# Sparse-attention decoder layer on 8 cores: the next head's query projection, block choice and mask loads sit at other places of the head loop, and the first head's loads at another place of the load program

## The edit

The q projection's second half for the next head runs as two matmuls a unit in units 6 to 13 (before: one a unit in units 6 to 21). Its block scores come at unit 18 (27), the choice on VectorE at units 20, 24 and 28 (30, 33, 36), the transpose at unit 34 and the copy at unit 36 (both after the loop). SyncE then stores the choice and issues three mask loads before it hands round the inverted sums of half 0 (before: after them and after the turn of half 1's sums); the other five masks come before the hand round of half 1's (before: after). The inversion of half 0's sums moves from unit 34 to behind the loop. For head 0, K, the bias, the choice and three masks are issued before the last store of V (before: after it).

```diff
--- before.py
+++ after.py
@@ -389,6 +389,20 @@
 
         def sp_program(h):
             e = Engine(h)
+            def load_kt(hd):
+                h.dma_start(out=kt_sb[hd % 2], in_=kT_d[hd]).then_inc(l_kt[hd % 2].handle, l_kt[hd % 2].up(hd, by=16))
+
+            def load_vh(hd):
+                h.dma_start(out=vh_sb[hd % 2], in_=v_d[hd]).then_inc(l_vh[hd % 2].handle, l_vh[hd % 2].up(hd, by=16))
+
+            def load_mask(hd, g):
+                if hd >= 1:
+                    e.wait_ge(dve_msk, hd - 1, max(i for i, u in enumerate(UNITS) if any(k[0] == g for k, _, _ in u[2])))
+                e.wait_ge(st_sel, hd)
+                src = sel_d[hd].rearrange("(n t) q -> n (t q)", t=8)[2 * g:2 * g + 2, 128 * g:1024].partition_broadcast(128)
+                dst = mask[:, m_off[g]:m_off[g] + 2 * m_w[g]].rearrange("p (a w) -> p a w", a=2)
+                h.dma_start(out=dst, in_=src).then_inc(l_mask[g].handle, l_mask[g].up(hd, by=16))
+
             e.wait_ge(l_vg[1][7])
             h.dma_start(out=past_s[:], in_=past_d.rearrange("p (t n) -> p t n", t=8)).then_inc(l_past.handle, l_past.up(by=16))
             h.dma_start(out=addc[:], in_=addc_d.rearrange("p (t n) -> p t n", t=8)).then_inc(l_addc.handle, l_addc.up(by=16))
@@ -418,37 +432,22 @@
                     h.dma_start(out=v_d[4 * half:4 * half + 4, :, n0:n0 + 3, :].rearrange("h p n d -> p h n d"), in_=vst[g % 2][:, 4 * half:4 * half + 4]).then_inc(
                         s.handle, s.up(g, by=16))
                     if g == 7 and half == 0:
+                        for i in range(4):
+                            e.wait_ge(st_ko[i], 4 + i)
+                        e.wait_ge(st_k[0], 6)
+                        e.wait_ge(st_k[1], 7)
+                        e.wait_ge(pe_kv, "v", 7, 2, 0)
+                        load_kt(0)
+                        e.wait_ge(pe_proj, "mv", 7, 1)
+                        h.dma_start(out=bsb, in_=bs_d.partition_broadcast(128)).then_inc(l_bs.handle, l_bs.up(by=16))
                         store_sel(h, e, 0)
-
-            def load_kt(hd):
-                h.dma_start(out=kt_sb[hd % 2], in_=kT_d[hd]).then_inc(l_kt[hd % 2].handle, l_kt[hd % 2].up(hd, by=16))
-
-            def load_vh(hd):
-                h.dma_start(out=vh_sb[hd % 2], in_=v_d[hd]).then_inc(l_vh[hd % 2].handle, l_vh[hd % 2].up(hd, by=16))
-
-            def load_mask(hd, g):
-                if hd >= 1:
-                    e.wait_ge(dve_msk, hd - 1, max(i for i, u in enumerate(UNITS) if any(k[0] == g for k, _, _ in u[2])))
-                e.wait_ge(st_sel, hd)
-                src = sel_d[hd].rearrange("(n t) q -> n (t q)", t=8)[2 * g:2 * g + 2, 128 * g:1024].partition_broadcast(128)
-                dst = mask[:, m_off[g]:m_off[g] + 2 * m_w[g]].rearrange("p (a w) -> p a w", a=2)
-                h.dma_start(out=dst, in_=src).then_inc(l_mask[g].handle, l_mask[g].up(hd, by=16))
-
-            for i in range(4):
-                e.wait_ge(st_ko[i], 4 + i)
-            e.wait_ge(st_k[0], 6)
-            e.wait_ge(st_k[1], 7)
-            e.wait_ge(pe_proj, "mv", 7, 1)
-            h.dma_start(out=bsb, in_=bs_d.partition_broadcast(128)).then_inc(l_bs.handle, l_bs.up(by=16))
-            e.wait_ge(pe_kv, "v", 7, 2, 0)
-            load_kt(0)
-            for g in range(3):
-                load_mask(0, g)
-            e.wait_ge(pe_kv, "v", 7, 2, 1)
+                        for m in range(3):
+                            load_mask(0, m)
             for half in range(2):
                 e.wait_ge(st_vo[half])
                 for p in range(2):
                     e.wait_ge(st_v[p][half], 6 + p)
+            e.wait_ge(pe_kv, "v", 7, 2, 1)
             load_vh(0)
             for g in range(3, 8):
                 load_mask(0, g)
@@ -478,16 +477,16 @@
                         e.wait_ge(pe_att, "pv", hd - 1, group_of(NU - 1))
                     load_kt(nxt)
                     load_vh(nxt)
-                hand_round(hd, 0)
-                turn_sums(hd, 1)
                 if nxt < 8:
                     store_sel(h, e, nxt)
                     for g in range(3):
                         load_mask(nxt, g)
-                hand_round(hd, 1)
+                hand_round(hd, 0)
+                turn_sums(hd, 1)
                 if nxt < 8:
                     for g in range(3, 8):
                         load_mask(nxt, g)
+                hand_round(hd, 1)
 
             e.wait_ge(pe_proj, "g2", 15, 1)
             for tt in range(6):
@@ -712,10 +711,12 @@
                     score(hd, ui)
                     if ui < 4:
                         proj((3,), *early, 0, range(4 * ui, 4 * ui + 4))
-                    elif 6 <= ui < 22:
-                        proj((3,), *early, 1, range(ui - 6, ui - 5))
-                    elif ui == 27 and nxt < 8:
+                    elif 6 <= ui < 14:
+                        proj((3,), *early, 1, range(2 * ui - 12, 2 * ui - 10))
+                    elif ui == 18 and nxt < 8:
                         block_scores((3,), nxt)
+                    elif ui == 34 and nxt < 8:
+                        transpose_sel((3,), nxt)
                     if ui >= LAG:
                         pv(hd, ui - LAG)
                 for n in range(LAG):
@@ -723,7 +724,6 @@
                     pv(hd, NU - LAG + n)
                 proj(SCORES, *late, 1)
                 if nxt < 8:
-                    transpose_sel(SCORES, nxt)
                     proj(SCORES, "u", nxt, 0)
                     mix(SCORES, nxt)
                     proj(SCORES, "u", nxt, 1)
@@ -1220,25 +1220,24 @@
                     seen(hd, ui)
                     if ui == LAST[0] + LAG:
                         take_sums(hd, 0)
-                    if ui == 22 and nxt < 8:
+                    if ui == 14 and nxt < 8:
                         q_in(nxt)
-                    if ui == 22 and nxt == 8:
+                    if ui == 14 and nxt == 8:
                         qc_in(0)
                     if ui == 10 and hd >= 1:
                         finish(hd - 1, 1)
-                    if ui == 34:
-                        invert_sums(hd, 0)
                     if nxt < 8:
-                        if ui == 30:
+                        if ui == 20:
                             past_scores(nxt)
-                        elif ui == 33:
+                        elif ui == 24:
                             three_best(nxt)
+                        elif ui == 28:
+                            seen_blocks(nxt)
                         elif ui == 36:
-                            seen_blocks(nxt)
+                            turned_sel(nxt)
+                invert_sums(hd, 0)
                 take_sums(hd, 1)
-                if nxt < 8:
-                    turned_sel(nxt)
-                else:
+                if nxt == 8:
                     qc_in(1)
                 finish(hd, 0)
                 invert_sums(hd, 1)
```

## The computation

```python
k_mean = k_blocks.mean(axis=3)
s_blk = jnp.einsum('bhqd,bhnd->bhqn', qc, k_mean)
s_blk = jnp.where(blk_ids < blk, s_blk, -jnp.inf)
_, sel = lax.top_k(s_blk, n_sel)                 # n_sel = 3
...
p = softmax(logits)                               # over the chosen blocks and the own one
y_a = attention(q, k, v) * silu(z_a)              # 8 heads of 128
y_g = gelu(u_g) * (w_causal @ layer_norm(gelu(v_g)) + b_s) * silu(z_g)
y_c = memory_attention(q_c, mem_k, mem_v) * silu(z_c)
merged = sum over the branches of sigmoid(gate) * (y @ w_branch)
x = layer_norm(alpha * x + merged @ w_out)
```

## Where the time went without the edit

| what | value |
|---|---|
| median of the runs | 1690.33 us (lowest 1690.07) |
| the profiled execution's own time | 1689.36 us |
| its span, slowest core | 1687.8 us (cores 1678.2 to 1687.8) |
| TensorE matmul busy | 1653.2 us, 98% |
| VectorE, ScalarE busy | 630.6 us (37%), 401.3 us (24%) |
| TensorE clock granted | 0.995 on the slowest core |
| chain that ended last | PE 91%, DMA 5%, DVE 1%, issue 1%, ACT 1% |

### One profiled run, no edit

One profiled execution on the slowest core, in us unless ns is written; L12 is line 12 of the kernel. 1 busy time (PEld: TensorE's weight loads), 2 busy tenths in 40 slices (PEclk: granted clock), 3 DMA queues, 4 the chain that ended last, 5 costly groups with the idle time before them and its releaser, 6 DMA issues.

```text
span 1687.8 us, 24023 instructions; the slowest of 8 cores (1678.2 to 1687.8 us)
## 1 busy us (share of the span) xinstructions
PE 1653.2 (98%) x8696; PEld 803.2 (48%) x8696; DVE 630.6 (37%) x1202; ACT 401.3 (24%) x692; POOL 114.9 (7%) x221
## 2 busy tenths in 40 slices
PE   8999999999999899999999999999999999999997
PEld 4444555555555444444444444444444444444443
DVE  2882112111112245555455435421221311312587
ACT  2210100001001455666555422411011011011000
POOL 3100000000000000000000010011110111100000
PEclk9999999999999999999999999999999999999999
DMA  9997254444463765577667362447566474442831
GB/s 139 179 169 134 67 100 90 90 87 89 90 125 67 165 147 149 129 158 164 145 134 159 64 106 38 82 75 115 86 95 111 75 131 71 77 78 45 257 148 75
DMA packets 80722, 190.08 MB, mean 113 GB/s; under 512 B 12704, under 2 KB 42016, under 8 KB 74720
## 3 DMA queue, kind: packets, MB, share of 16 engines
q0 software_dynamic: 31248, 110.18, 40.5%
q1 hardware_dynamic: 49360, 78.36, 16.2%
HBM read 273.09 MB, written 25.59 MB: 177 GB/s over the span
## 4 chain that ended last, share of the span: by engine, by line
PE 91%; DMA 5%; DVE 1%; issue 1%; ACT 1%; POOL 0%; SPq 0%; DVEq 0%; ACTq 0%; POOLq 0%
PE ps L585 38%; PE ps L785 10%; PE ps L640 10%; PE ps L625 7%; PE ps L795 7%; PE ps L561 3%; PE ps L569 3%; PE ps L680 3%; PE ps L665 3%; DMA R_P<-wmv 3%; DMA R_MG<-v_scr 1%; PE ps L633 1%; PE ps L551 1%; PE ps L543 1%; DMA R_MG<-wBvg 1%
## 5 line engine op out<-in xcount | busy, mean ns | idle before, releaser
L585 PE MATMUL ps<-R_XT,R_P 128*128 128x512 bf16 x3072 | 704.0, 379 | 1.6 <-DVE R_P L1215 0.9
L585 PEld LDWEIGHTS ps<-R_XT,R_P 128*128 128x128 bf16 x3072 | 297.8, 98 | 347.6 <-issue 6.1
L785 PE MATMUL ps<-R_Y,R_P 128*128 128x512 bf16 x768 | 168.4, 379 | 0.0
L640 PE MATMUL ps<-R_MG,R_P 128*128 128x512 bf16 x768 | 168.1, 379 | 0.0
L902 ACT ACTIVATE R_P<-ps 128x512 bf16<-128x512 f32 (+2 forms) x320 | 160.4, 563 | 31.9 <-PE ps L665 27.0
L625 PE MATMUL ps<-R_P,R_Y 128*128 128x384 bf16 x1024 | 167.7, 326 | 0.0
L937 ACT ACTIVATE R_P<-ps 128x512 f32<-128x512 f32 x96 | 57.3, 597 | 418.2 <-PE ps L585 418.1
L1287 DVE TENSOR_TENSOR rden<-ps,R_P 128x512 f32<-128x512 f32 x32 | 22.1, 692 | 320.1 <-PE ps L785 320.1
L1179 DVE TENSOR_TENSOR R_P<-R_P 128x512 bf16<-128x512 bf16 (+2 forms) x336 | 115.9, 374 | 45.0 <-ACT R_P L902 40.1
L625 PEld LDWEIGHTS ps<-R_P,R_Y 128*128 128x128 bf16 x1024 | 100.2, 98 | 67.1
L680 PE MATMUL ps<-R_P,R_MG 128*128 128x512 bf16 (+3 forms) x432 | 115.3, 309 | 13.3 <-DVE R_P L1179 7.7
(11 more groups left out here) (124 smaller groups left out, 1110.9 us busy)
## 6 DMA issues: line engine op xcount, KB each, us to landing
R_P<-wA POOLq DMA_DIRECT2D x96, 512.0 KB, 6.1
R_P<-xc POOLq DMA_DIRECT2D x8, 1536.0 KB, 14.6
R_P<-wbr POOLq DMA_DIRECT2D x48, 256.0 KB, 5.4
R_MG<-kT_scr SPq DMA_DIRECT2D x8, 1024.0 KB, 5.1
R_MG<-v_scr SPq DMA_DIRECT2D x8, 1024.0 KB, 9.2
kT_scr<-R_P SPq DMA_DIRECT2D x8, 768.0 KB, 4.2
v_scr<-R_P SPq DMA_DIRECT2D x16, 384.0 KB, 2.7
R_Y<-wA POOLq DMA_DIRECT2D x8, 512.0 KB, 18.0
```

Of the source, the lines that this page charges most:

```text
L585: i = h.matmul(PS[bank_of[name]][:, :], lhsT=ws[sl][:, kc, :], rhs=xT[:, kc, half * 512:(half + 1) * 512], start=kc == 0, stop=kc == 15)
L640: i = h.matmul(PS[b][:, :], lhsT=xc[g % 2][:, kc, t * 128:(t + 1) * 128], rhs=wB[:, half, kc, :], start=kc == 0, stop=kc == 15)
L785: i = h.matmul(PS[b][:, :], lhsT=wbr_sb[fc % 2][br][:, kc, :], rhs=Y[:, br * 8 + kc, half * 512:(half + 1) * 512], start=kc == 0, stop=kc ...
```

## On the chip

Slower: a run takes 1.4% more time than it did.

The change makes the kernel slower: 1715.3 us (median), against 1690.07 us for the kernel before measured beside it; ratio 1.0143, 95% interval 1.0123 to 1.0164. The ratio leaves out the one slow run of each kernel (2014 and 2008 us; in the second, four cores ran at a lower granted clock). The cores spread too: 1687.0 to 1718.8 us in the profiled execution, against 1678.2 to 1687.8 us.

The account below looks back on a forecast made before the run. TensorE was taken to bound the kernel, so only its idle time could be won: 4.7 us in head 0 plus 5 us in seven heads, about 10 us, made 1690 into 1680 us, range 1672 to 1690 us.

Parts of the forecast that it names:

- Head 0's wait for V: Head 0: TensorE's 4.67 us wait for V vanishes, as V's load goes out about 2 us earlier into an emptier queue; 4.7 us.
- The head loop: Seven heads that prepare another: TensorE's late mask waits shrink as the block choice moves to units 20 to 28; 5 us.
- two late waits of TensorE for a mask: Late in the loop of seven heads: waits of 0.38 and 0.63 us for a VectorE mask, right behind the block choice.
- ScalarE's pace: From unit 14 on ScalarE, 0.58 us a unit against TensorE's 0.43, limits the loop's gain to 0.5 to 1 us.
- The hand round behind the masks: Half 0's inverted sums behind three masks: 9.5 us store, `finish` some 5 us later, mixing bank free with 2 to 3 us spare.
- The forecast's other condition: Half 1's sums behind five masks miss unit 10 of the next head: each head loses 1 to 3 us, about 1700 us.
- The worst case that I named: Slower queue or half 1's sums late: 1 to 3 us lost a head, about 1700 us; slower by over 2% given 0.03.

## Looking back

### Why the prediction was wrong

I forecast 1680 us, 10 us faster; the kernel took 1715.3 us, 25 us slower. The cause is SyncE's new order in the head loop: small transfers that VectorE waits for are issued behind three mask loads, 1.4 MB in all (2 x (1024 + 896 + 768) elements of 2 bytes on 128 partitions). VectorE, held by them, empties the PSUM bank of the mixing product late, and TensorE waits for that bank. Undoing this order (with the inversion of the sums back at its old place) and keeping the rest gave 1679.27 us; the order and the inversion's new place alone, in the old kernel, gave 1769.35 us; and the changed kernel with nearly all of the three masks' bytes taken away, but its order and the inversion's new place kept, gave 1676.12 us in one run. So it is the bytes ahead and not the inversion's place.

**Head 0's wait for V (forecast: 4.7 us gained, as V's load goes out 2 us earlier into an emptier queue).** It did go, but head 0's part alone gained 1.4 us. Only half of the reason held: V's load went out no earlier, but landed in 5.7 to 11.1 us in place of 18.0 to 25.2 us. The term was read on the slowest core, and only three of eight cores had the wait (2.7 to 4.7 us); the kernel's time is that of the slowest core, and with the wait gone another core, with new waits of 2.31 and 1.80 us in later heads, set the time. The right question was how many cores show the wait.

**The head loop (forecast: 5 us gained in seven heads).** Right in sign and size, and partly in its reason. With the old order of SyncE a head took 48.3 to 48.5 us against 48.9 us, 0.4 to 0.6 us less where I took 0.7; that makes 3 to 4 us over seven heads. The fastest core, which had no wait for V where the kernel before was profiled, went from about 1678 to about 1673 us. The whole of the change without the new order gained 8.6 us, near the 10 us of the sum. As the two terms gained 1.4 and about 5 us by themselves, some 2 us of this come only with both together, and no run says how. The forecast gain was to come from two late waits of TensorE for a mask; they went, but a new one of 0.68 us came, and the waits that the trace lists account for 1.2 of 2.4 us in four heads. That ScalarE's pace would not turn the gain into a loss held; that it capped the gain is not shown.

**The hand round behind the masks (forecast: `finish` 5 us later, the bank free with 2 to 3 us to spare, and about 1700 us only if the queue is slower or half 1's sums come too late).** This is the step that failed. The wait for the store alone was priced about rightly: 9.5 us forecast, 9.5 us in the first head (601.08 to 610.54) and 6.3 to 9.5 us in all seven. What it sets off was left out:
- The load behind it landed another 4.8 us later (610.54 to 615.30). The forecast put this load at nothing, though the kernel before shows 4.7 us for the same load, issued at 703.35. The store alone makes 4.8 us of delay in these rows, the 5 us of the forecast; with the load `finish` came 9.6 us later in the head, and VectorE stood 10.4 to 12.6 us for it in each of the seven heads.
- Half 1's sums, which had turned ahead of the masks, now start only once that store is done, and come back at 620.88. Their inversion stands on VectorE ahead of the mixing operations, so `finish` was not the last thing the bank waited for. In the five heads with long waits for the bank VectorE waited 3.8 to 4.1 us for these sums, in the two with short ones 1.2 and 1.6 us. With half 0's hand round put ahead of the masks and half 1's left behind them, a wait of 13.7 us for the bank remained and the time was 1696.99 us.

TensorE was ready for the bank at 616.2 us and got it at 622.2: in place of 2 to 3 us to spare, 6 us short. An estimate from the same rows splits this: `finish` and the operation behind it ended at 616.86, the bank takes another 0.69 us to empty, and so the late `finish` alone would have made it about 1.5 us short, and half 1's sums the rest. On the profiled core that made 29.1 us of waits in seven heads.

The forecast's other condition, half 1's sums too late for unit 10 of the next head, came true as well, on some cores. Half 1's `finish` waited up to 3.35 us for them on the profiled core and up to 4.64 us on core 2. TensorE's waits for masks rose from 7.7 us to 18.4 us on core 6 and to 14.9 us on core 7, where the waits for the bank were 11.1 and 13.9 us.

**The clock (not in the forecast at all).** After each of the five waits of 4.8 to 6 us TensorE's granted clock was at 0.50 (behind one of them 0.60 and then 0.51), that is 1.2 instead of 2.4 GHz, for about 3 to 5 us, and the next 16 matmuls took 5.1 to 6.0 us instead of 3.6. Over five such waits that is 9.3 us more, a third on top of the waits. The Trainium skill, page "TensorE: Matmul & The Clock Gate", section "What's actually happening", says that a monitor of how busy TensorE has been sets its clock to one of these two levels; the trace agrees, 1.00 before the wait and 0.50 behind it. The worst case that I named, 1 to 3 us a head and about 1700 us, had no term for this nor for half 1's sums ahead of the mixing operations.

The account of the profiled core: the same core took 1684.9 us before and 1718.8 us after, 33.9 us more. The bank's waits (29.1) and the clock behind them (9.3) make 38.4; the waits for masks stayed (12.1 us before, 11.8 us after). So the rest of the change gave this core some 4 to 5 us back. This is rough, as the same core took 1678 us in one other run of the kernel before and 1689 us in another, but it fits the 5 us of the fastest core.

### What to carry to other kernels

Before a large load is moved ahead of a small transfer in one queue, follow the small transfer's whole chain: here every later store and load in program order waited behind the masks, and the engine that consumes them in program order may hold something quite different, here a PSUM bank. When two such chains (half 0 and half 1) share the queue, price both; with one of them repaired the kernel was still 0.56% slower than before. Price the load that follows a store too, from a row of its own. And read a wait on all cores before you count it as a gain: a wait that three of eight cores have is worth what the next slowest core allows.

### What the runs showed of the hardware

A 2 KB store took 9.5 us from issue to the next step behind three broadcast loads (6.3 to 9.5 us over seven heads), and 2.0 us when these filled one partition (1.4 to 2.0 us). In the kernel with half 0's hand round ahead of the masks and half 1's sums behind them, a store of 8 KB took 13.8 us.

The cost of the lower clock did not follow the length of the wait ahead of it. Core 4's longest waits (5.99 and 5.58 us) stand before its slowest 16 matmuls (6.02 and 5.75 us), and after 1.38 us it paid nothing (3.61 us). But a wait of 6.71 us in the kernel with half 0's hand round ahead of the masks was followed by 5.17 us, and core 0 of the changed kernel has this row, 5.30 us after a wait of only 1.97 us, with a granted clock of 0.57 in the 3.4 us behind it:

```profile
618.63 5.30 PE L584 MATMUL ps<-R_XT,R_P 128*128 128x512 bf16 x16 [1.97 <-DVE R_P L1142]
```
